# Conformer block: one channel chunk per weight unit, convolution taps summed in PSUM, layer norm in one pass

### What is the reference?

```python
def conformer_conv(h, w_pw1, dw_w, dw_b, ln_g, ln_b, w_pw2):
    a, g = jnp.split(h @ w_pw1, 2, axis=-1)
    u = a * jax.nn.sigmoid(g)
    u = causal_dwconv(u, dw_w, dw_b)
    u = jax.nn.silu(layer_norm(u, ln_g, ln_b))
    return u @ w_pw2

def layer_norm(x, g, b):
    xf = x.astype(jnp.float32)
    mu = jnp.mean(xf, axis=-1, keepdims=True)
    xc = xf - mu
    y = xc * lax.rsqrt(jnp.mean(xc * xc, axis=-1, keepdims=True) + EPS)
    return (y * g.astype(jnp.float32) + b.astype(jnp.float32)).astype(x.dtype)
```

### Which lines change?

Each weight unit of the first pointwise product now holds the value and the gate of one chunk, and is loaded in two transfers. TensorE does 0, 8, 8, 8, 9, 10, 15 and 16 taps of chunks 0 to 7, ScalarE one, and VectorE 30, 22, 22, 22, 21, 20, 15 and 14. VectorE sums in two PSUM banks; for chunks 1 to 6 one of them is the bank that TensorE has summed its taps in. In chunks from 2 on, TensorE also adds minus the channel mean of chunk 0 (the pivot) to the bank; GpSimd adds it to chunks 0 and 1. TensorE's taps of chunk n stand in the middle of unit n + 1. The sums and the sums of squares for the layer norm are taken from the chunks as they come, by GpSimd, ScalarE and TensorE, and the variance is mean of squares minus square of mean. The first two units of the second pointwise product are multiplied together for chunks 0 to 4.

The diff, cut to its core:

```diff
-TAPS_PE = 10
-TAPS_PE_LAST = 14
+TAPS_PE = (0, 8, 8, 8, 9, 10, 15, 16)
+TAPS_ACT = 1
+TAPS_DVE = tuple(TAPS - n - TAPS_ACT for n in TAPS_PE)
+POOL_SUMS = 4
...
+        TAP_BANKS, SUM_BANK, SQUARE_BANK = ((4, 5), (6, 7)), 4, 5
...
# VectorE
+            def pw1_window(n):
+
+                j = n % 2
+                dve.wait_ge(s_mm, U_PW1 + n + 1)
+                dve.wait_ge(g_s, n + 1)
+                tt(UPAD[:, n, PADU:], PS_[:, 2 * j, :], TF[:, j, :], ALU.mult).then_inc(g_u, 1)
+                dve.wait_ge(g_u, n + 1)
                 dve.tensor_copy(sc_(S_DUMP), sc_(S_EPS)).then_inc(s_ev, 1)
+                lo_half(U_PW1 + n + 2, j, 0)
+                lo_half(U_PW1 + n + 2, j, 1)
+
+            def taps(n):
+
+                done, single = sum(TAPS_DVE[:n]), n == DC - 1
+                a, b = (PS_[:, bank, :] for bank in TAP_BANKS[n % 2])
+                for tap in range(TAPS_DVE[n]):
+                    src, w = UPAD[:, n, tap:tap + T], col("dw_w0", 8 * tap + n)
                     if tap == 0:
+                        dve.tensor_scalar(b, src, w, col("dw_b", n), ALU.mult, ALU.add).then_inc(g_v, 1)
+                        continue
+                    if tap == 1 and n == 0:
+                        dve.tensor_scalar(a, src, w, None, ALU.mult).then_inc(g_v, 1)
+                        continue
+                    if tap == 1 and not single:
+                        dve.wait_ge(g_m, n)
+                    if single:
+                        dve.wait_ge(g_v, done + tap)
+                    elif tap >= 2:
                         dve.wait_ge(g_v, done + (tap - 1))
+                    acc = a if tap % 2 and not single else b
+                    stt(acc, src, w, acc, ALU.mult, ALU.add).then_inc(g_v, 1)
+                dve.wait_ge(g_v, done + TAPS_DVE[n])
+                dve.wait_ge(g_p, n + 1)
+                tt(CP[:, n, :], b, CP[:, n, :], ALU.add).then_inc(g_o, 1)
+                dve.wait_ge(g_o, n + 1)
+                if single:
+                    dve.wait_ge(g_m, n)
+                tt(CV[:, n, :], a, CP[:, n, :], ALU.add).then_inc(g_x, 1)
+
+            for n in range(DC):
+                pw1_window(n)
+                taps(n)
+
+            dve.wait_ge(n_s, DC - POOL_SUMS - 1)
+            dve.wait_ge(n_d, 1)
+            stt(R[:, :], PS_[:, SQUARE_BANK, :], 1.0 / D, TF[:, 0, :], ALU.mult, ALU.subtract).then_inc(n_v, 1)
...
# TensorE
+            def taps(n):
+
+                first = sum(TAPS_PE[:n])
+                o = PS_[:, TAP_BANKS[n % 2][0], :]
+                pe.wait_ge(g_u, n + 1)
+                if n >= 2:
+                    pe.wait_ge(g_x, n - 1)
+                    pe.wait_ge(g_c, 1)
+                for k in range(TAPS_PE[n]):
                     pe.wait_ge(g_d, first + (k + 1))
+                    tap = TAPS - TAPS_PE[n] + k
+                    mm = pe.matmul(o, DG[:, n % 2, k, :], UPAD[:, n, tap:tap + T], start=(k == 0),
+                                   stop=(n == 1 and k == TAPS_PE[n] - 1))
+                if n >= 2:
+                    mm = pe.matmul(o, MASK[:, :], CV[:, 0, :], start=False, stop=True)
                 mm.then_inc(g_m, 1)
 
+            def unit_with_taps(n):
+
+                u, j = U_PW1 + n, n % 2
+                pe.wait_ge(s_ev, u - 1)
+                for k in range(8):
+                    if k == 0 or k == 4:
+                        pe.wait_ge(s_lo, u * 2 + (k // 4 + 1))
+                    if k == 4 and n >= 2:
+                        taps(n - 1)
...
+            taps(DC - 1)
+            pe.wait_ge(g_x, DC - 1)
+            pe.wait_ge(n_p, POOL_SUMS)
+            pe.matmul(PS_[:, SUM_BANK, :], ONES[:, :], SQ[:, :], start=True, stop=False)
+            pe.wait_ge(n_b, POOL_SUMS)
+            pe.matmul(PS_[:, SQUARE_BANK, :], ONES[:, :], SQS[:, :], start=True, stop=False)
+            for n in range(POOL_SUMS + 1, DC):
+                pe.wait_ge(g_x, n + 1)
+                mm = pe.matmul(PS_[:, SUM_BANK, :], ONES[:, :], CV[:, n, :], start=False, stop=(n == DC - 1))
+                if n == DC - 1:
+                    mm.then_inc(n_1, 1)
+                pe.wait_ge(n_q, n + 1)
+                pe.matmul(PS_[:, SQUARE_BANK, :], ONES[:, :], TA[:, n % 2, :], start=False, stop=(n == DC - 1)
+                          ).then_inc(n_s, 1)
```

More of the change, by code:

```diff
@@ L76 @@
 S_GS0, S_MG0, S_GS1, S_MG1, S_Q8 = 66, 74, 82, 90, 98
-ST_X0, ST_Y0, ST_X1, ST_Y1, ST_X2, ST_F0, ST_X3, ST_MEAN, ST_VAR, ST_F1 = range(10)
+ST_X0, ST_Y0, ST_X1, ST_Y1, ST_X2, ST_F0, ST_X3, ST_F1 = range(8)
 def summed(a):
@@ L90, in window_mods @@
     return range(first, first + (2 if u % 3 == 0 else 1))
-def squares(stat):
-    return stat if stat <= ST_MEAN else stat - 1
 def program(nc, i, out):
@@ L136, in program @@
         FL = at("FL", 180.5, [P, 8, P], F32R)
-        DG = at("DG", 172.5, [P, 2, TAPS_PE_LAST, P])
+        DG = at("DG", 172.5, [P, 2, max(TAPS_PE), P])
+        PIVOT = at("PIVOT", 64, [P, T])
+        CP = at("CP", 48, [P, 8, T])
+        SQS = at("SQS", 76, [P, T])
         WP = at("WP", 184.5, [P, 4, P])
@@ L168, in program @@
         s_raw = [sem("unit_loaded_even"), sem("unit_loaded_odd")]
+        s_gate = [sem("gate_columns_loaded_even"), sem("gate_columns_loaded_odd")]
         s_hi, s_lo = sem("half_unit_hi"), sem("half_unit_lo")
@@ L195, in program @@
         a_ot, a_h = sem("attn_out_turned"), sem("attn_out_hi")
[L196 to L199, removed]
+        g_s, g_u, g_v, g_o, g_d, g_m = (sem("conf_" + x) for x in
+                                        ("sigmoid", "input", "tap", "scaled_sum_added", "diagonals", "taps_pe"))
+        g_p, g_x, g_z, g_n, g_c, g_k = (sem("conf_" + x) for x in
+                                             ("scaled_tap", "chunk", "first_chunks_centred",
+                                              "first_mean", "first_mean_copied", "minus_mean_weights"))
+        n_q, n_s, n_p, n_b, n_1 = (sem("ln_" + x) for x in
+                                   ("square", "sums_pe", "sums_pool", "squares_pool", "channel_sum"))
+        n_d, n_v, n_l, n_r = (sem("ln_" + x) for x in ("mean_squared", "variance", "ln", "rsqrt"))
+        n_c, n_t, n_a, n_h = (sem("ln_" + x) for x in ("centred", "scaled", "silu", "hi"))
         s_zero = sem("pads_cleared")
@@ L323, in _ @@
             pw1, pw2 = wview("odd_w_pw1_2"), wview("odd_w_pw2_2")
-            with sp.Fori(0, 4) as it:
-                load(it * 2 + U_PW1, 0, pw1, it * UW + D)
-                load(it * 2 + (U_PW1 + 1), 1, pw1, it * P + it * P)
+            pw1 = pw1.rearrange("p k (h n) -> p k h n", h=2)
+            for n in range(DC):
+                sp.wait_ge(s_lo, (U_PW1 + n) * 2 - 2)
+                sp.dma_start(RAW[:, n % 2, :, 0:P], pw1[:, :, 0, n * P:n * P + P]).then_inc(s_raw[n % 2], 16)
+                sp.dma_start(RAW[:, n % 2, :, P:UW], pw1[:, :, 1, n * P:n * P + P]).then_inc(s_gate[n % 2], 16)
             with sp.Fori(0, 2) as it:
@@ L383, in _, with add_sums @@
                     step += 1
+            pool.wait_ge(a_s, 8 * (HEADS // 2))
+            pool.memset(MASK[:, :], -1.0 / P).then_inc(g_k, 1)
+            def add_sums(n):
+                pool.wait_ge(g_x, n + 1)
+                pool.wait_ge(n_p, n - 1)
+                pool.tensor_tensor(SQ[:, :], SQ[:, :], CV[:, n, :], ALU.add).then_inc(n_p, 1)
+                pool.wait_ge(n_q, n + 1)
+                pool.wait_ge(n_b, n - 1)
+                pool.tensor_tensor(SQS[:, :], SQS[:, :], TA[:, n % 2, :], ALU.add).then_inc(n_b, 1)
+            pool.wait_ge(g_x, 2)
+            pool.wait_ge(g_c, 1)
+            pool.tensor_tensor(CP[:, 0, :], CV[:, 0, :], PIVOT[:, :], ALU.add).then_inc(g_z, 1)
+            pool.tensor_tensor(CV[:, 1, :], CV[:, 1, :], PIVOT[:, :], ALU.add).then_inc(g_z, 1)
+            pool.wait_ge(g_z, 2)
+            pool.tensor_tensor(SQ[:, :], CP[:, 0, :], CV[:, 1, :], ALU.add).then_inc(n_p, 1)
+            pool.wait_ge(n_q, 2)
+            pool.tensor_tensor(SQS[:, :], TA[:, 0, :], TA[:, 1, :], ALU.add).then_inc(n_b, 1)
+            add_sums(2)
+            add_sums(3)
+            add_sums(4)
         @block.scalar
@@ L393, in hi_half @@
                     act.wait_ge(s_raw[j], (u - j) * 8 + 16)
+                    if isinstance(u, int) and U_PW1 <= u < U_PW2:
+                        act.wait_ge(s_gate[j], (u - U_PW1 - j) * 8 + 16)
                 a, b = (0, 4) if half == 0 else (4, kn)
@@ L402, in square @@
             def square(stat, m, src):
-                q = 8 * squares(stat) + m
+                q = 8 * stat + m
                 act.wait_ge(s_xu, q + 1)
@@ L637, in _ @@
             prep_late(U_PW1 + 1)
[L639 to L656, removed]
-            act.preload_act_table_set(SIGMOID)
[L659 to L664, removed]
@@ L665, in _ @@
-            for c in range(2):
-                diagonals(3, c, TAPS_PE_LAST)
-            act.preload_act_table_set(LN_EXP)
[L668 to L675, removed]
@@ L676, in _, with square_chunk @@
-            rms(ST_VAR, 1.0 / D)
```

(166 more changed lines are left out.)

### Where does the old version spend its time?

The page is one execution under the profiler, slowest core; times in us unless marked ns, Lnnn a source line. Parts: engine busy times, 40 slices in busy tenths (PEclk is TensorE's granted clock), DMA queues, the critical chain, the costliest instruction groups (busy, mean ns, idle before and its releaser), DMA issues.

```text
span 1922.2 us, 22210 instructions
## 1 busy us (share of the span) xinstructions
PE 1758.0 (91%) x7664; PEld 1413.3 (74%) x7664; DVE 1130.7 (59%) x1738; ACT 660.8 (34%) x971; POOL 21.0 (1%) x52
## 2 busy tenths in 40 slices
PE   5899959999999499779899999989996889999999
PEld 4788838888888378567688888876662768888887
DVE  5698655343434653444664573667999567457373
ACT  2232225232323333442442341434323544244142
POOL 0000000000000000300000000000000000000000
PEclk7799879999999799899899999998998989999999
DMA  6576402233333122001233323232110122322322
GB/s 227 170 224 222 129 22 88 89 108 88 105 92 107 40 86 90 23 0 44 66 108 100 98 87 110 77 98 66 48 61 22 60 71 87 109 88 87 109 77 77
DMA packets 173860, 176.02 MB, mean 92 GB/s; under 512 B 3032, under 2 KB 173276, under 8 KB 173804
## 3 DMA queue, kind: packets, MB, share of 16 engines
q1 hardware_dynamic: 173804, 175.29, 28.6%
HBM read 173.15 MB, written 2.10 MB: 91 GB/s over the span
## 4 chain that ended last, share of the span: by engine, by line
PE 87%; DVE 7%; ACT 2%; issue 2%; DMA 1%; DVEq 0%; SPq 0%; ACTq 0%
PE PSUM L1153 25%; PE PSUM L1154 25%; PE PSUM L1155 25%; PE PSUM L1369 3%; DVE SQ L722 1%; PE PSUM L1279 1%; PE PSUM L1181 1%; PE PSUM L1173 1%; PE PSUM L1296 1%; DMA XROW<-in_x 1%; DVE X L771 1%; PE PSUM L1220 1%; DMA ARAW<-in_ada_w 1%; PE PSUM L1280 0%; DVE TA L744 0%
## 5 line engine op out<-in xcount | busy, mean ns | idle before, releaser
L1153 PE MATMUL PSUM<-XH,WH 128*128 128x512 f32 x1504 | 593.9, 395 | 24.5 <-DVE XL L753 11.4
L1154 PE MATMUL PSUM<-XL,WH 128*128 128x512 f32 x1504 | 589.2, 392 | 0.0
L1155 PE MATMUL PSUM<-XH,WL 128*128 128x512 f32 x1504 | 588.9, 392 | 0.0
L395 ACT ACTIVATE WH<-RAW 128x1024 fp32r<-128x1024 f32 x280 | 287.3, 1052 | 869.9 <-PE PSUM L1155 852.4
L1153 PEld LDWEIGHTS PSUM<-XH,WH 128*128 128x128 f32 x1504 | 285.1, 190 | 93.4 <-issue 34.1
L709 DVE TENSOR_TENSOR WL<-RAW,WH 128x1024 fp32r<-128x1024 f32 x280 | 335.1, 1221 | 8.3 <-ACT WH L395 8.3
L1154 PEld LDWEIGHTS PSUM<-XL,WH 128*128 128x128 f32 x1504 | 285.2, 190 | 60.9 <-issue 1.9
L1155 PEld LDWEIGHTS PSUM<-XH,WL 128*128 128x128 f32 x1504 | 284.7, 189 | 59.8
L1153 PE MATMUL PSUM<-HH,WH 128*128 128x512 f32 x660 | 260.1, 394 | 5.3 <-DVE HL L1031 4.9
L1155 PE MATMUL PSUM<-HH,WL 128*128 128x512 f32 x660 | 259.1, 393 | 0.0
L1154 PE MATMUL PSUM<-HL,WH 128*128 128x512 f32 x660 | 259.0, 392 | 0.0
(11 more groups left out here) (185 smaller groups left out, 1349.3 us busy)
## 6 DMA issues: line engine op xcount, KB each, us to landing
RAW<-in_ffn_w_up SPq DMA_DIRECT2D x44, 1024.0 KB, 5.1
ARAW<-in_ada_w SPq DMA_DIRECT2D x24, 1024.0 KB, 5.2
RAW<-in_mlp_w_in SPq DMA_DIRECT2D x16, 1024.0 KB, 5.7
RAW<-in_mlp_w_out SPq DMA_DIRECT2D x16, 1024.0 KB, 5.1
RAW<-in_ffn_w_down SPq DMA_DIRECT2D x16, 1024.0 KB, 5.0
RAW<-in_sc_w_in SPq DMA_DIRECT2D x12, 1024.0 KB, 5.2
RAW<-in_odd_w_pw SPq DMA_DIRECT2D x12, 1024.0 KB, 5.2
RAW<-in_even_w_in SPq DMA_DIRECT2D x8, 1024.0 KB, 6.0
```

The costliest lines, as they stand in the source:

```text
L395: act.activation(WH[:, j, a:b, :], RAW[:, j, a:b, :], ACT.Copy).then_inc(s_hi, 1)
L1153: pe.matmul(o, wh, mh[:, k, :], start=(k == 0), stop=False)
L1154: pe.matmul(o, wh, ml[:, k, :], start=False, stop=False)
L1155: mm = pe.matmul(o, wl, mh[:, k, :], start=False, stop=(k == kn - 1))
```

### How fast was the old version?

| | |
|---|---|
| time, median of 3 runs | 1922.41 us (1922.08 to 1922.82) |
| the profiled execution's own time | 1924.36 us |
| its span | 1922.2 us |
| TensorE matmul, busy | 1758.0 us (91%) |
| VectorE, busy | 1130.7 us (59%) |
| ScalarE, busy | 660.8 us (34%) |
| GpSimd, busy | 21.0 us (1%) |
| taps on TensorE, 176 records of 88 matmuls | 78.3 us |
| mean granted TensorE clock | 0.946 of full speed |

### What was predicted before the run?

VectorE and TensorE taking turns on each chunk was to bound the stage: chunks end near 1502, about 1511 with slow starts, conv 2 starts near 1523, 27 us later. Taken as +23: 1945 us, 8 in 10 between 1928 and 1958.

### Faster or slower?

Change in run time: +2.1%.

| | before | after |
|---|---|---|
| time, median | 1922.28 us (4 runs, 1922.08 to 1922.82) | 1962.52 us (4 runs, 1961.53 to 1962.96) |
| ratio, 95% interval | | 1.0208 (1.019 to 1.0226) |
| span of the profiled execution | 1922.2 us | 1961.2 us |
| first product of conv 1 to first product of conv 2 | 192.2 us | 230.5 us |
| VectorE busy, whole kernel | 1130.7 us | 1125.0 us |

The kernel became 40 us slower, and the stage shows it. Here is the chain of waits of the changed kernel in this stage, to be read beside the earlier trace rows. "issue" is time for which the profile names nothing that was waited for; TensorE is idle in it, and the row behind it is what it did next.

A forecast was written before the change was run, and what follows sets the result against it.

The forecast's parts named there:

- the two engines would do a chunk one after the other: Conformer stage, chunks 1 to 6: TensorE's and VectorE's taps run in turn, 23.1 to 25.2 us per chunk, 144.4 in all.
- The slow starts: TensorE's taps after about 5 us idle per cycle run slower; seven such starts cost up to 12.6 us.
- about 1511: Trace time in us for the end of chunk 7, from near 1502 plus the slow starts of TensorE's taps.
- At 0.60 it would give back 10 us: VectorE's taps into PSUM: a pace of 0.60 us, shown by no row, would return 10 us.
- The tail: One-pass layer norm after chunk 7, from sum matmuls to silu and split: some 12 us, then conv 2 starts near 1523.
- Conv 2's own 45 us stay: Second pointwise product, after the layer norm: its own time of 45 us doesn't change.
- the forecast 23: Whole kernel: +23 us, somewhat less than the 27 us by which conv 2 was to start later.
- The way to no slowdown: VectorE's PSUM taps run near 0.54 us (20 us back) and the clock doesn't drop: 1918 us; chance of same 0.03.

### Why was the prediction right in kind and too small in size?

The main cause of the measured 40 us is that VectorE's second tap of chunks 1 to 6 accumulates onto the bank that TensorE has to fill first, while TensorE can't fill it before VectorE has written that chunk's input. The engines take turns where they used to run side by side. With the shared bank joined from the twelfth tap on, and nothing else changed, the kernel took 1924.5 us; with VectorE's odd taps summed in SBUF and TensorE's bank added last, 1923.5; the kernel before took 1923.9 in that series. The changed kernel took 1962.5, against 1922.3.

- That the two engines would do a chunk one after the other, and that this outweighs the shorter layer norm: right. From chunk 0's input to the last add of chunk 7 the prediction summed 184.7 us at full clock (24.2 + 144.4 + 16.1). The trace of the changed kernel has 204.8 (1318.09 to 1522.89), of which TensorE's taps ran 20.1 us over full rate (0.86 us each); what is left is 184.7. That it agrees to the tenth is partly luck: chunks 1 to 6 came out at 144.2, and chunk 0 at 24.4.
- The slow starts were the term that failed. "Seven slow starts cost up to 12.6" took 1.8 us for each, from one case in the kernel before, where 3.4 us idle preceded the taps (no row shown with the prediction has this idle time; the trace has 3.39), and then reckoned with only about 9 of it in "about 1511". The seven groups of taps ran over by 3.2, 1.9, 2.8, 3.2, 3.2, 3.1 and 2.6 us, 20.1 in all. With extra matmuls in TensorE's idle time the kernel took 1943.7 us, about 20 us less by the ratios to the kernel before (1.0208 and 1.0104), and the overrun fell from 20.1 to 1.9 us, so the mechanism was right and its size wrong. In the changed kernel conv 2's matmuls, behind 5.8 us idle, start at 0.43 us each and go on at 0.23. The Trainium skill (TensorE: Matmul & The Clock Gate, Part 1) describes a gate that passes half of the clock pulses or all of them, by how busy the array has been; the trace agrees with two such rates.
- "At 0.60 it would give back 10 us, so I take somewhat less than the sum": this took 4 us off (27 to 23) for a faster pace of VectorE's taps into PSUM, which no row showed. The pace was 0.66 us, as in SBUF: nothing came back.
- The tail, "some 12 us": right. From the last add of chunk 7 to conv 2's first product it is 11.9 us (1522.89 to 1534.77), where the kernel before had 20.3 (1475.49 to 1495.80). That is a gain of 8.4 us. The last add of chunk 7, before (chain of waits) and after (VectorE's timeline):

```profile
1474.79 0.70 DVE CV L1089
```

```profile
1522.20 0.69 DVE L1139 TENSOR_TENSOR CV<-PSUM,CP 128x512 f32<-128x512 f32 x1 [3.21 <-PE PSUM L1423]
```

- "Conv 2's own 45 us stay": 46.5 in place of 45.25, at a granted clock of 0.94 instead of 0.97; and the stage began 0.7 us later.
- The sum: the forecast 23, plus 7.5 (slow starts of 20.1 instead of 12.6), 3.6 (12.6 instead of the 9 reckoned with), 4 (the pace that gave nothing back), 1.2 and 0.7 makes 40.0. Up to the end of conv 2 the two traces differ by 40.2 us; their whole spans differ by 39.0, as the rest of the changed kernel took 1.2 us less, at a granted clock of 0.99 instead of 0.98. So the account is good to about 1 us.
- The way to no slowdown that the prediction named, a pace of 0.54 us in PSUM and a clock that doesn't drop (1918 us; its terms, 23 less 20 and less 9, give 1916), fell on both counts: 0.66, and 20.1 us lost.

Where the layer norm's 8.4 us go once the turn-taking is gone is seen in the trace of the kernel that joins the bank late: its last add of chunk 7 ends at 1485.3 us, 9.8 us later than in the kernel before (1475.5). VectorE's timeline has that add waiting for TensorE:

```profile
1484.62 0.69 DVE L1141 TENSOR_TENSOR CV<-PSUM,CP 128x512 f32<-128x512 f32 x1 [3.88 <-PE PSUM L1425]
```

So TensorE sets the end there. It has 6.0 us less to do than before (74 taps and seven pivot matmuls instead of 88 taps, at 0.86), but it idles 15.4 us instead of 3.4, and its taps run 5.8 us over full rate instead of 1.8. The largest piece is new: 9.63 us idle in its third unit, while VectorE does chunk 0's 30 taps alone, and 3.2 us over in the taps behind it. The wait for ScalarE before chunk 7's taps (2.96 us, 1465.0 to 1468.0) is not new: ScalarE makes the diagonals only after the product has ended, and the kernel before waited 3.39 us for them at its last two chunks. No run takes away the wait for chunk 0 alone, so this account is read from the trace and not tried.

### What carries over to other kernels?

Before two engines are given one accumulator, look who has to be first: a sum that starts from another engine's result makes all of one's work wait for all of the other's, while a private sum that is joined late costs one add or a dozen chained steps (0.13 us more each here). Price a wait on TensorE twice, once for the wait and once for the slow clock behind it; here the slow clock was about half of the net loss. An engine that is 90% busy over the kernel can still be the one that waits in the stage at hand: count the round trip, not the sums of work.

### What did the runs show of the hardware?

- The slow clock behind a wait of TensorE did not grow with the wait: after 3.9, 4.3, 4.5, 5.2, 6.0 and 9.6 us idle the taps lost 3.1, 1.9, 3.2, 2.8 to 3.2, 2.6 and 3.2 us. After 3.0 us (bank joined late) and 3.4 us (kernel before) they lost 1.9 and 1.8; after 1.3 and 1.5 us, under 0.3.
- A VectorE tap (multiply by a column, add, 128x512 float32) starts every 0.66 us with two sums in turn, in PSUM and in SBUF, and every 0.79 us on one PSUM sum (13 in 10.26 us).
- GpSimd's adds slow VectorE where VectorE reads two SBUF tiles: 1.09 us a tap instead of 0.74, and in the changed kernel one pair of low-half subtractions took 3.94 us instead of 2.35. The multiply that starts the odd sum in SBUF took 0.78 instead of 0.48. Taps with the sum in PSUM kept 0.74. The Trainium skill (GPSIMD Engine Reference, Key points) states that GpSimd shares its SBUF interfaces with VectorE, with contention for VectorE instructions "with two SBUF inputs"; by that rule PSUM sums are spared, and the trace agrees.
